# Differential attention: the four score products of a unit issued as one group, the second map's smaller product first

**Profiler page.** How to read it: one execution, slowest core, us unless ns; L and a number is a source line. 1 busy time by engine, 2 the same in 40 slices (tenths; PEclk the granted TensorE clock), 3 DMA queues, 4 the chain that set the end, 5 groups by cost and what they waited for, 6 DMA issues and landing times.

```text
span 1173.5 us, 21260 instructions
## 1 busy us (share of the span) xinstructions
PE 1072.3 (91%) x6192; PEld 557.2 (47%) x6193; DVE 380.8 (32%) x990; ACT 259.5 (22%) x652; POOL 454.9 (39%) x500
## 2 busy tenths in 40 slices
PE   3799999999999998789999979998999999899874
PEld 2344444445666444345555535554555445455322
DVE  4211101026775135722232222222232222232365
ACT  3100010115665022011221211221112111122320
POOL 2011100004776132555555534554455545455200
PEclk9899999999999999889999989999999999899898
DMA  9931011055001411698998998999999999997295
GB/s 351 380 134 72 1 71 72 5 200 226 1 1 47 171 54 54 262 356 338 407 407 345 406 402 312 406 409 410 378 406 408 409 368 389 410 387 281 65 385 203
DMA packets 82611, 304.81 MB, mean 260 GB/s; under 512 B 16920, under 2 KB 17488, under 8 KB 65936
## 3 DMA queue, kind: packets, MB, share of 16 engines
q1 hardware_dynamic: 60272, 267.82, 58.3%
q0 software_dynamic: 17984, 33.63, 7.7%
q10 hardware_dynamic: 4320, 2.91, 0.8%
HBM read 293.76 MB, written 30.43 MB: 276 GB/s over the span
## 4 chain that ended last, share of the span: by engine, by line
PE 70%; DMA 14%; SPq 6%; DVE 4%; issue 4%; ACT 0%; POOL 0%; POOLq 0%; DVEq 0%; ACTq 0%
PE ps L1064 24%; PE ps L808 15%; PE ps L1093 11%; DMA hreg<-in_w_up 6%; PE ps L888 5%; PE ps L844 4%; DMA heap<-y_rows 3%; PE ps L874 3%; DMA heap<-in_w_mod 2%; SPq L464 2%; DMA heap<-in_w_up 2%; PE ps L1082 2%; PE ps L756 2%; PE ps L864 1%; SPq L468 1%
## 5 line engine op out<-in xcount | busy, mean ns | idle before, releaser
L1064 PE MATMUL ps<-heap,sreg 128*64 128x256 f32 x2560 | 315.7, 390 | 18.0 <-DMA heap<-in_w_up 11.0
L1064 PEld LDWEIGHTS ps<-heap,sreg 128*64 128x64 f32 x2560 | 180.8, 139 | 149.0 <-issue 68.8
L1615 POOL DMA_INDIRECT hreg<-h_rows,take x168 | 170.5, 1015 | 59.5 <-issue 55.1
L1633 POOL DMA_INDIRECT y_rows<-freg,put x100 | 103.9, 1039 | 228.0 <-issue 220.7
L1093 PE MATMUL ps<-heap,sreg 128*64 128x512 f32 x800 | 190.4, 597 | 0.6 <-ACT sreg L685 0.6
L808 PE MATMUL ps<-heap,hreg 128*128 128x512 f32 x416 | 184.0, 597 | 2.3 <-DVE hreg L1193 2.3
L1464 DVE TENSOR_TENSOR sreg<-ps,heap 128x128 f32<-128x128 f32 x100 | 29.1, 291 | 419.6 <-ACT heap L698 419.6
L808 PEld LDWEIGHTS ps<-heap,hreg 128*128 128x128 f32 x416 | 78.0, 192 | 93.2 <-issue 92.1
L1455 DVE STREAM_TRANSPOSE sreg<-hreg 128x512 f32<-128x512 f32 x81 | 90.0, 1111 | 8.9 <-DMA hreg<-h_rows,take 7.7
L690 ACT ACTIVATE freg<-ps 128x512 f32<-128x512 f32 x100 | 59.7, 597 | 149.7 <-PE ps L1093 149.7
L1093 PEld LDWEIGHTS ps<-heap,sreg 128*64 128x64 f32 x800 | 57.7, 138 | 72.9 <-issue 58.6
(11 more groups left out here) (254 smaller groups left out, 950.3 us busy)
## 6 DMA issues: line engine op xcount, KB each, us to landing
heap<-in_w_down SPq DMA_DIRECT2D x63, 1024.0 KB, 13.6
heap<-in_w_gate SPq DMA_DIRECT2D x43, 1024.0 KB, 11.3
heap<-in_w_up SPq DMA_DIRECT2D x43, 1024.0 KB, 14.4
heap<-in_w_mod SPq DMA_DIRECT2D x12, 2048.0 KB, 11.2
hreg<-in_w_gate SPq DMA_DIRECT2D x20, 1024.0 KB, 11.5
hreg<-in_w_up SPq DMA_DIRECT2D x20, 1024.0 KB, 14.9
heap<-in_w_in SPq DMA_DIRECT2D x5, 2048.0 KB, 20.3
heap<-y_rows SPq DMA_DIRECT2D x5, 2048.0 KB, 10.8
```

The source lines that it names most:

```text
L1064: last = mm(pair(turnbuf(u))[64 * f:64 * f + 64], xgT[:, turnbuf(u), k], gu[:, :, k, P * f:P * f + P], start=(k == 0), stop=(k == KC - 1))
L1615: pool.indirect_dma_start(xg(u % U)[:, s * 256:s * 256 + 256], None, h2_dram.rearrange("r (q n) -> (r q) n", q=4), bass.IndirectOffsetOnAx ...
L1633: pool.indirect_dma_start(y_dram.rearrange("r (f n) -> (r f) n", f=2), bass.IndirectOffsetOnAxis(put[:, (u - 1) % U, 0:1], 0), yb[:, (u - ...
```

**Old kernel.**

- median of 3 runs: 1175.21 us (1174.16 to 1178.07)
- the profiled execution: 1175.63 us, span 1173.5 us
- PE busy: 1072.3 us, 91% of the span
- DVE, ACT, POOL busy: 380.8, 259.5, 454.9 us
- attention loop: about 252 to 373 us of the span
- PE L844, scores: 54.5 us busy, 192 passes
- PE L864, L874 on the chain that ended last: 1%, 3% of the span

**Task.**

```python
def diff_attn_block(q, k, v, lam):
    s = jnp.einsum("bqhmd,bkhmd->bhmqk", q, k).astype(jnp.float32) * (DIFF_HEAD_DIM ** -0.5)
    p = jax.nn.softmax(s, axis=-1)
    a = p[:, :, 0] - lam * p[:, :, 1]
    return jnp.einsum("bhqk,bkhe->bqhe", a.astype(v.dtype), v)
```

**Change tried.** The fourth product of a unit (map 0, keys 512 to 767) is moved up behind the other three, ahead of the transposes. The order within the group becomes: map 1 keys 0 to 255, map 0 keys 0 to 511, map 1 keys 256 to 767, map 0 keys 512 to 767. The last still waits for the other product that writes its bank; this is now the first one of the group and no longer the third. The consumers (the row maxima on VectorE and a later copy on GpSimd) wait for the fourth product as they did, under a new name of the semaphore.

```diff
-            def scores_early(n):
+            def scores(n):
                 need(pe, exped, n - 1)
+                score(n, 1, 0, 256).then_inc(s_part, 1)
                 score(n, 0, 0, 512)
-                score(n, 1, 0, 256)
-                score(n, 1, 256, 512).then_inc(s_done[1], 1)
-
-            def scores_late(n):
-                pe.wait_ge(s_done[1], n + 1)
-                score(n, 0, 512, 256).then_inc(s_done[0], 1)
+                score(n, 1, 256, 512)
+                pe.wait_ge(s_part, n + 1)
+                score(n, 0, 512, 256).then_inc(s_done, 1)
...
             for n in range(2, UNITS + 6):
                 if n < UNITS:
-                    scores_early(n)
+                    scores(n)
                 if n >= 6:
                     turn_out_rows(n - 6, min(n - 3, UNITS))
                 if 2 <= n < UNITS + 2:
                     turn_probs(n - 2, 0)
-                if n < UNITS:
-                    scores_late(n)
                 if 3 <= n < UNITS + 3:
                     values(n - 3, n - 5)
...
             def row_max(n, m):
-                dve.wait_ge(s_done[0], n + 1)
+                dve.wait_ge(s_done, n + 1)
```

More of the change, by code:

```diff
@@ L200, in build @@
         g_done, g_ready, fmix_done, fmix_ready = sem("g_done"), sem("g_ready"), sem("fmix_done"), sem("fmix_ready")
-        s_done, recips = [sem("s_done0"), sem("s_done1")], sem("recips")
+        s_done, s_part, recips = sem("s_done"), sem("s_part"), sem("recips")
         nmax, exped = sem("nmax"), sem("exped")
@@ L891, in out_half @@
                     last.then_inc(wo_done, 1)
-            scores_early(0)
-            scores_late(0)
+            scores(0)
             modulation(2)
             pe.wait_ge(fmix_ready, 2)
-            scores_early(1)
-            scores_late(1)
+            scores(1)
             modulation(3)
@@ L1573, in _ @@
                     o_rms_(n - 3)
-            pool.wait_ge(s_done[0], UNITS)
+            pool.wait_ge(s_done, UNITS)
             pool.tensor_copy(vfull.rearrange("p t k n -> p (t k) n"), vcode[:].unsqueeze(2).broadcast_to([P, NT * TOPK, NH]))\
```

**Outcome.** The edit saved 1.3% of the run time.

The changed kernel takes 1160.86 us (median of 4 runs, 1159.39 to 1161.75) against 1174.68 us for the kernel before, in runs taken side by side. The ratio is 0.9874, 95% interval 0.9854 to 0.9895: about 14.8 us faster by the ratio (12.3 to 17.2); the two medians are 13.8 us apart. The profiled execution after took 1161.75 us, its span is 1159.9 us. In what follows, one execution of the kernel with map 0's large product first took 1578.20 us at a mean granted clock of 0.656, and its time and ratio are those of the other three.

The account below looks back on a forecast made before the run. TensorE was taken to bound the attention loop, with the loop through VectorE and ScalarE next at 4.1 us a round. A gain of 0.54 us in each of 22 rounds, about 12 us, led to 1163.5 us, range 1160.5 to 1169.5.

Parts of the forecast that it names:

- TensorE sets the pace and the two maps overlap: Attention loop: TensorE busy all 45.00 us; three score products take 1.56 us, against 2.21 us one after the other.
- The group grows by 0.05 to 0.1 us for the start and the wait: Score group with the fourth product added: 0.05 to 0.1 us allowed for a staggered start and the wait.
- the net, 0.55 us: TensorE's round: about 0.55 us less, from the fourth product's 0.63 us less what the group grows by.
- only asks for the first product: The fourth product's wait in the score group: needs only the first product; counted within the group's 0.05 to 0.1 us.
- The next limit is 4.1 us, through VectorE and ScalarE: Loop of exponentials, reciprocals, combination and row maximum: permits 4.1 us a round, just what TensorE would then take.
- 0.54 us in each of 22 rounds, about 12 us: Attention loop's total gain: 0.54 us saved in each of 22 rounds, about 12 us.
- The maps no longer overlap, 1185 us: Strongest way to the other side: group takes 2.65 us, 22 rounds cost 10 us more; chance of slower 0.03.
- The gain reaches the end: After the attention: DMA is idle in the loop and what follows waits for TensorE, so the gain should reach the end.

**Why the prediction was right about the cause and too low on the gain.**

The main cause: the fourth score product of a unit now runs in the row half of TensorE that the other map leaves free, at no cost in the group. A group of four takes 1.49 us from its start to the next transpose, as the group of three did, and the 0.63 us that the fourth product had for itself are gone. A steady round falls from 4.645 to 4.08 us. With all four products moved together but the fourth waiting for map 1's large product, so that it can't run beside it, the group took 2.24 us, a steady round 4.83 us and the kernel 1.0026 times (1.0007 to 1.0045) the time of before.

- **TensorE sets the pace and the two maps overlap.** Right in the steady rounds. With all four in one group but the fourth held until map 1's large product was through, the kernel was a little slower (above); with the new order of the first three and the fourth left alone behind the four transposes, it stayed where it was (0.9986, 0.9965 to 1.0006). In three early rounds, which have no output to transpose, TensorE was not the only limit: they fell from 4.64 to 4.39 us by the move alone, without the overlap. The Trainium skill ("TensorEngine Tiling (Array Packing)", Theoretical Speedup) puts the gain for contractions of 64 or fewer at up to twice. This trace agrees as far as it goes: 2 x 768 columns in two passes would be 2.65 us one after the other, at the projection's 0.442 us for 512 columns, and took 1.49 us. The 0.442 us, which the prediction used too, are a little high, since they are an average that includes stretches at a lower clock: 16 such passes took 8.85 us at a granted clock of 0.74 (40 to 54 us) and 6.87 us later, 0.429 us each. That changes none of its conclusions.
- **The group grows by 0.05 to 0.1 us for the start and the wait.** The size of the net, 0.55 us, was right (0.565), but by luck, as the place wasn't. The group grows by nothing. Instead the values, which need VectorE's copy of the transposed output, start 0.70 us after the four transposes begin and no longer 0.59: the product that filled this gap has moved away.
- **The wait "only asks for the first product", so it costs nothing.** Right, but the prediction didn't see how much hangs on "first". With map 0's large product first and the same small product second, the wait was released 1.20 us after the group's start and not 0.75, the group took 1.82 us, a steady round 4.41 us, and the ratio to before was 0.9910 (0.9877 to 0.9943). The order is worth 0.33 us in a steady round, more than half of the 0.565.
- **The next limit is 4.1 us, through VectorE and ScalarE.** Right. With 0.22 us taken from TensorE's round it stayed at 4.075 us; with a 0.5 us shorter row maximum it stayed at 4.08 us. In the steady rounds the two limits meet, and neither alone has more to give. In the early rounds without an output to transpose, the loop through VectorE and ScalarE is the limit: the shorter row maximum took such a round from 4.07 to 3.64 us.
- **"0.54 us in each of 22 rounds, about 12 us", hence 1163.5 us.** This term was too small, and it is the step that failed. The measured gain is 14.8 us (12.3 to 17.2). The kernel took 1160.86 us; on the 1175.21 us from which the prediction started, the measured ratio gives 1160.4 us, just under the range of 1160.5 to 1169.5. By the traces the loop gives 14.4 us once a chance stretch at half clock is taken out: 1.50 us from units 0 and 1, which stand ahead of the loop and were not counted; 2.26 us from unit 3 to unit 5; 9.97 us in the 18 steady rounds after that; 0.68 us at the last unit; and nothing from unit 2 to unit 3, where TensorE waits for ScalarE instead (0.69 us). The stretch from unit 3 to 5 gives twice its share because the row maxima of unit 2 begin 1.20 us sooner after the start of that unit's scores (1.68 us against 2.88), and with them the copy for which TensorE had waited 1.44 us, then 0.24 us. With only units 0 to 3 changed, the kernel was 3.3 us (1.1 to 5.6) faster.
- **The maps no longer overlap, 1185 us.** It didn't come to that; each order tried has map 0's large product beside map 1's. The price was set a little low: it compares with 1.56 us, the length of the records of three products, where those three take 1.49 us from their start to what follows.
- **The gain reaches the end.** Right: from the end of the loop to the end of the kernel are 800.94 us before and 801.94 us after.

Between the two profiled executions, 1.22 us were lost ahead of the loop, in code that the change doesn't touch. The first tile of the input projection took 9.90 us against 8.85, at a granted clock of 0.65 against 0.74 (40 to 54 us). The other way, the kernel before had 3.4 us at 1.2 GHz, from about 273 to 276 us, worth 1.41 us. A run of the new order alone had the same 1.45 us wait of TensorE ahead of that place and full clock behind it, so a single profile's dip shouldn't be counted as gain or loss of a change.

**What to carry to other kernels.**

Where two independent products of 64 channels each use one half of TensorE's rows, give both halves the same number of columns in one uninterrupted group, and let the one product that must wait find its row half busy anyway. If that wait is for a product of the other half (a shared bank), issue that product first: here its end was not reported before that of the product ahead of it (1.20 us against 0.75 us until the waiting product's weights were loaded). Count such a gain over all groups, also those ahead of the steady loop, and read the start of a pipeline by itself, as an earlier result there can remove a wait of its own.

**What was not expected of the hardware.**

- The end of a 256-column product in one row half, issued second, released a wait only after the 512-column product of the other half, issued first, was through: 1.20 us after the start of the group against 0.75 us when it was issued first. The semaphore itself was incremented late, at 1.16 us against 0.71. Whether the report alone is late, or the product itself is held, these runs don't tell, as the ends of matmul records are modelled.
- A fourth product in a busy group costs nothing measurable (1.49 us with three or four), while alone it costs 0.63 us, more than the 0.44 us that its two passes of 256 columns need at the projection's rate.
- The granted clock fell from 2.4 to 1.2 GHz for 3.4 us in one execution, about 1.5 us after TensorE had waited for 1.44 us, and did not in another kernel with a wait of 1.45 us at the same place.
